# Twelve load slots, three joint first and last units, and one table of timed steps in a hybrid decoder layer

### What does this kernel compute?

```python
h = rms_norm(x, norm_g)
q, k, v, g_attn, xr, g_lru, m_attn, m_lru = split(h @ w_in)      # x: 512 x 2048, w_in: 2048 x 10240
q, k = rms_norm(q, q_norm_g), rms_norm(k, k_norm_g)              # 8 heads of 128
ya = moba_attention(q, k, v) * silu(g_attn)                      # causal; 2 blocks of 256 keys
xr = causal_depthwise_conv(xr, conv_w, conv_b)                   # 4 taps
r, i = sigmoid(xr @ w_r + b_r), sigmoid(xr @ w_i + b_i)          # 8 blocks of 128
yb = scan(h_t = a_t h_{t-1} + sqrt(1 - a_t^2) i_t x_t, a = sigmoid(lam)^(8 r)) * silu(g_lru)
merged = sigmoid(m_attn) * (ya @ w_up_attn) + sigmoid(m_lru) * (yb @ w_up_lru)
x = x + merged @ w_out
x = x + (p @ w_ple) * sigmoid(rms_norm(x, ple_norm_g) @ w_ple_gate + b_ple_gate)
```

### What does the change do?

Three more slots for loads are open from the start (12 for 9), one more in the lru area, and the slots called late lie in the front of `act` and open once the last unit's first half has been used. The first three units take their first halves, then their second halves; their pieces are issued beside the loads of x, which alternate with those of weights. Eight group slabs follow. The last three units also go first halves first. Behind them stand 18 group slabs instead of 14, and none between the v slabs. A small calculation places every step by an assumed time, and all engines walk this one list; TensorE's steps can now stand between quarters of a unit slab. The padded rows of the convolution and the gate weights have two buffers, and the low part of the convolved rows is computed on VectorE instead of GpSimd.

```diff
-SPLIT_LEAD = 5
-FILL_SLABS = 14
-V_SLABS = 1
+FIRST = 3
+JOINT = 3
+FIRST_FILL = 8
+FILL_SLABS = 18
+V_SLABS = 0
 LAST_FILL = 3
...
-    units = [("unit", u, s) for s in range(2) for u in range(2)]
-    units += [("unit", u, s) for u in range(2, len(UNITS)) for s in range(2)]
-    gaps = len(units) - 4
+    slabs += [("unit", u, s) for s in range(2) for u in range(FIRST)]
+    last = len(UNITS) - JOINT
+    units = [("unit", u, s) for u in range(FIRST, last) for s in range(2)]
     early = len(between) - FILL_SLABS - V_SLABS * (KC - 1) - LAST_FILL
+    fill(FIRST_FILL)
     for i, unit in enumerate(units):
         slabs.append(unit)
-        if i >= 3:
-            fill(early * (i - 2) // (gaps + 1))
+        fill(FIRST_FILL + (early - FIRST_FILL) * (i + 1) // len(units))
+    slabs += [("unit", last + u, s) for s in range(2) for u in range(JOINT)]
     fill(taken + FILL_SLABS)
...
-LOADS = ([("x", 0), ("w", 0), ("w", 1)] + [("x", i) for i in range(1, XT_SLABS // 2)] + [("w", 2), ("w", 3)]
-         + [("x", i) for i in range(XT_SLABS // 2, XT_SLABS)] + [("w", w) for w in range(4, NW)])
+LOADS = [("x", 0), ("w", 0), ("x", 1), ("w", 1), ("x", 2), ("w", 2), ("x", 3), ("x", 4), ("w", 3), ("x", 5), ("w", 4),
+         ("x", 6), ("w", 5), ("x", 7)] + [("w", w) for w in range(6, NW)]
...
+PIECES = {"unit": 4, "rows": PAIR, "group": 1, "v": 1}
+PIECE_US = {"unit": 1.45, "rows": 2.9, "group": 0.95, "v": 0.95}
+PE_US = {"rstd": 1.9, "gates": 1.5, "q_turn": 0.7, "gl_turn": 0.7, "scores": 1.9, "probs_turn": 0.7, "ya_turn": 0.7,
+         "m_turn": 0.7, "x1_turn": 0.7, "x1_sum": 0.4}
+START_US, RSTD_US, CHAIN_US, SPLIT_US = 9.5, 40.0, 12.0, 9.0
...
+    def unit_done(u, t):
+        kind, h = UNITS[u]
+        if kind == "xr":
...
+            conv.append(max([take + 0.8] + [c + CHAIN_US for c in conv[-1:]]))
+            at(take, "xr_take", n)
+            at(conv[n], "conv", n)
+            at(conv[n] + 3.2, "xc_split", n)
+            at(conv[n] + 5.1, "gates", n)
...
+    for i, w in enumerate(SPLIT_SLABS[FIRST * PAIR:], FIRST * PAIR):
+        when = max(end[SPLIT_SLABS[i - SPLITS]] + 0.2, start[w] - SPLIT_US)
+        add(when, "hi", w)
+        add(when + 1.1, "lo", w)
...
-STAGES = 9
-YB_AT = later(LAST_LRU, 22)
-SOFT_AT = later(LAST_UNIT, 14)
-AREAS = [("stage", STAGES, None, None), ("lru", 5, YB_AT, None), ("late", 8, LAST_UNIT, None),
+STAGES = 12
+YB_AT = slab_at(STEP_AT["yb", 0])
+SOFT_AT = slab_at(STEP_AT["probs_turn", QUAD - 1])
+AREAS = [("stage", STAGES, None, None), ("lru", 6, YB_AT, None), ("late", 8, LAST_HALF, None),
...
-            xr_pad = area.enter_context(nc.sbuf_tensor("xr_pad", [P, 4 + SEQ], F32))
+            xr_pad = area.enter_context(nc.sbuf_tensor("xr_pad", [P, 2, 4 + SEQ], F32))
...
-            for w in range(len(STEPS)):
-                for name, n in STEPS[w]:
-                    if name == "xc_split":
-
+            for name, n in SEQUENCE:
+                    if name == "wg":
                         pool.wait_ge(wg_hi_ready, n + 1)
...
-                        pool.wait_ge(xc_hi_ready, n + 1)
-                        pool.tensor_tensor(xc_lo, xc[:, :], xc_hi.bitcast(F32), ALU.subtract).then_inc(xc_split, 1)
...
+                    if name == "xc_split":
+                        dve.wait_ge(xc_hi_ready, n + 1)
+                        dve.tensor_tensor(xc_lo, xc[:, :], xc_hi.bitcast(F32), ALU.subtract).then_inc(xc_split, 1)
```

More of the change, by code:

```diff
@@ L56 @@
 UNITS = [("xr", h) for h in range(HEADS)] + [("k", half * QUAD + i) for i in range(QUAD) for half in range(2)]
+K_ORDER = [u for u, (kind, h) in enumerate(UNITS) if kind == "k"]
+XR_ORDER = [u for u, (kind, h) in enumerate(UNITS) if kind == "xr"]
 GROUPS = [("gl", 0), ("q", 0), ("ml", 0), ("ml", 1), ("ga", 0), ("ma", 0), ("ma", 1), ("ple", 0), ("ple", 1),
@@ L60 @@
 CHUNKS = {"q": KC, "gl": KC, "ga": KC, "ml": KC, "ma": KC, "ub": HEADS, "ua": HEADS, "ple": PC, "out": KC, "gate": KC}
-FILL_SLABS = 14
-V_SLABS = 1
+GROUP_OF = {name: g for g, name in enumerate(GROUPS)}
+XT_SLABS = KC // PAIR
+FIRST = 3
[3 more added lines that the diff above has]
+V_SLABS = 0
 LAST_FILL = 3
@@ L77, in fill @@
         taken = max(taken, upto)
-    units = [("unit", u, s) for s in range(2) for u in range(2)]
-    units += [("unit", u, s) for u in range(2, len(UNITS)) for s in range(2)]
-    gaps = len(units) - 4
+    slabs += [("unit", u, s) for s in range(2) for u in range(FIRST)]
+    last = len(UNITS) - JOINT
+    units = [("unit", u, s) for u in range(FIRST, last) for s in range(2)]
     early = len(between) - FILL_SLABS - V_SLABS * (KC - 1) - LAST_FILL
+    fill(FIRST_FILL)
     for i, unit in enumerate(units):
         slabs.append(unit)
-        if i >= 3:
-            fill(early * (i - 2) // (gaps + 1))
+        fill(FIRST_FILL + (early - FIRST_FILL) * (i + 1) // len(units))
+    slabs += [("unit", last + u, s) for s in range(2) for u in range(JOINT)]
     fill(taken + FILL_SLABS)
-    for i in range(KC // PAIR + 1):
-        if i < KC // PAIR:
+    for i in range(XT_SLABS + 1):
+        if i < XT_SLABS:
             slabs.append(("rows", i, 0))
@@ L105 @@
 GROUP_END = {g: w for w, (kind, g, k) in enumerate(SLABS) if kind == "group" and k == CHUNKS[GROUPS[g][0]] - 1}
-GROUP_START = {g: w for w, (kind, g, k) in enumerate(SLABS) if kind == "group" and k == 0}
 ROWS_AT = {i: w for w, (kind, i, s) in enumerate(SLABS) if kind == "rows"}
 V_AT = {k: w for w, (kind, k, s) in enumerate(SLABS) if kind == "v"}
-GROUP_OF = {name: g for g, name in enumerate(GROUPS)}
-LAST_LRU, LAST_UNIT = UNIT_END[HEADS - 1], UNIT_END[len(UNITS) - 1]
+LAST_UNIT = UNIT_END[len(UNITS) - 1]
+LAST_HALF = SLABS.index(("unit", len(UNITS) - 1, 0))
 W_ROW = {w: i for i, w in enumerate(w for w in range(NW) if SLABS[w][0] != "rows")}
@@ L115 @@
 SPLIT_NO = {w: i for i, w in enumerate(SPLIT_SLABS)}
-SPLIT_FOR = {max(SPLIT_SLABS[i - SPLITS], SPLIT_SLABS[i] - SPLIT_LEAD): SPLIT_SLABS[i]
-             for i in range(SPLITS + 1, len(SPLIT_SLABS))}
-XT_SLABS = KC // PAIR
-LOADS = ([("x", 0), ("w", 0), ("w", 1)] + [("x", i) for i in range(1, XT_SLABS // 2)] + [("w", 2), ("w", 3)]
-         + [("x", i) for i in range(XT_SLABS // 2, XT_SLABS)] + [("w", w) for w in range(4, NW)])
-LOAD_OF = {what: i for i, what in enumerate(LOADS)}
-SLAB_US = {"unit": 5.6, "group": 0.95, "rows": 5.6, "v": 1.0}
@@ new lines, with make_pieces @@
+PIECES = {"unit": 4, "rows": PAIR, "group": 1, "v": 1}
[3 more added lines that the diff above has]
+START_US, RSTD_US, CHAIN_US, SPLIT_US = 9.5, 40.0, 12.0, 9.0
+def make_pieces():
+    half = XT_SLABS // 2
+    first = [(0, 0), (0, 1), (1, 0), (1, 1), (0, 2), (2, 0), (2, 1), (1, 2), (2, 2)]
+    first += [(u, i) for i in range(3, XT_SLABS) for u in range(FIRST)]
+    pieces = [(u + FIRST * (i // half), i % half) for u, i in first]
+    return pieces + [(w, i) for w in range(FIRST * 2, NW) for i in range(PIECES[SLABS[w][0]])]
@@ new lines, in make_sequence, with at, add, step_done @@
+def make_sequence():
+    done, coming, order = [], [], [0]
+    start, end, steps_at = {}, {}, {}
+    def at(t, name, arg=0):
+        order[0] += 1
+        coming.append((t, order[0], name, arg))
+    def add(t, name, arg):
+        done.append((t, len(done), name, arg))
+        steps_at[name, arg] = t
+    def unit_done(u, t):
+        kind, h = UNITS[u]
+        if kind == "xr":
+            n = XR_ORDER.index(u)
+            take = max(t + 0.3, rstd_at)
+            if n >= 2:
+                take = max(take, conv[n - 2] + 3.3)
+            if takes:
+                take = max(take, takes[-1] + 0.1)
+            takes.append(take)
+            conv.append(max([take + 0.8] + [c + CHAIN_US for c in conv[-1:]]))
[3 more added lines that the diff above has]
+            at(conv[n] + 5.1, "gates", n)
+        else:
+            n = K_ORDER.index(u)
+            at(t + 0.2, "k_take", n)
+            if n % 2:
+                at(t + 1.9, "scores", n // 2)
+        if u == len(UNITS) - 1:
+            for i in range(QUAD - 1):
+                at(t + 0.5 + 1.5 * i, "probs_turn", i)
+    def step_done(name, n, t):
+        if name == "rstd":
+            at(t, "root")
+        if name == "gates":
+            at(t + 0.2, "decay", n)
+            at(t + 4.4, "lru_root", n)
+            at(t + 7.2, "scan", n)
+            if n + 1 < HEADS:
+                at(t + 1.0, "wg", n + 1)
+            else:
+                at(t + 10.5, "yb")
+        if name == "scores":
+            root = max([t + 0.2] + [steps_at["exp", n - 1] + 3.2 for _ in range(n > 0)])
+            at(root, "k_root", n)
+            at(root + 7.8, "exp", n)
+            steps_at["exp", n] = root + 7.8
+            if n == QUAD - 1:
+                at(root + 11.3, "probs_turn", n)
+        if name == "probs_turn":
+            at(t + 0.2, "probs_keep", n)
+    def slab_done(w, t):
+        kind, n, s = SLABS[w]
+        if kind == "unit" and s == 1:
+            unit_done(n, t)
+        if kind == "v" and n == KC - 1:
+            at(t + 0.2, "ya")
```

(213 more changed lines are left out.)

36 lines of the change are left out of this document (14 added, 22 removed).

### Where does the old version spend its time?

The page is one execution under the profiler, slowest core; times in us unless marked ns, Lnnn a source line. Parts: engine busy times, 40 slices in busy tenths (PEclk is TensorE's granted clock), DMA queues, the critical chain, the costliest instruction groups (busy, mean ns, idle before and its releaser), DMA issues.

```text
span 582.9 us, 6606 instructions; the slowest of 8 cores (564.2 to 582.9 us)
## 1 busy us (share of the span) xinstructions
PE 508.8 (87%) x2205; PEld 283.4 (49%) x2205; DVE 182.0 (31%) x206; ACT 179.4 (31%) x225; POOL 65.2 (11%) x89
## 2 busy tenths in 40 slices
PE   2849853999999899999999999979999999767764
PEld 1636422556656465565656566327767633112210
DVE  4884425246145262333152350430111010001001
ACT  4832444553535436222241421243222000001000
POOL 1464212141112311000000000000000000000000
PEclk9989878788888788888999999979999999999799
DMA  8938533477777486897888889999999999999993
GB/s 245 285 118 242 174 109 109 153 214 215 238 195 220 132 232 214 274 334 219 254 248 247 262 254 263 293 315 331 341 317 339 331 334 326 338 327 328 340 326 130
DMA packets 41952, 148.14 MB, mean 254 GB/s; under 512 B 4800, under 2 KB 5952, under 8 KB 41920
## 3 DMA queue, kind: packets, MB, share of 16 engines
q1 hardware_dynamic: 40912, 146.80, 80.8%
q10 hardware_dynamic: 1008, 0.92, 0.5%
HBM read 147.18 MB, written 0.52 MB: 253 GB/s over the span
## 4 chain that ended last, share of the span: by engine, by line
PE 65%; DMA 9%; DVE 8%; SPq 7%; issue 4%; ACT 4%; POOL 2%; DVEq 0%; ACTq 0%; POOLq 0%
PE bank L564 24%; PE bank L554 9%; PE bank L555 8%; PE bank L556 8%; SPq L452 7%; DMA probs_stages<-w_slabs 4%; DMA stage<-w_slabs 3%; PE bank L577 3%; PE bank L590 3%; DMA stage<-xT 3%; PE bank L578 3%; PE bank L579 2%; DVE xc L951 1%; PE bank L670 1%; POOL parts L534 1%
## 5 line engine op out<-in xcount | busy, mean ns | idle before, releaser
L554 PE MATMUL bank<-act,w_hl 128*128 128x512 f32 x256 | 110.3, 431 | 20.6 <-DVE w_hl L872 15.6
L555 PE MATMUL bank<-act,w_hl 128*128 128x512 f32 x256 | 106.1, 415 | 0.0
L556 PE MATMUL bank<-act,w_hl 128*128 128x512 f32 x256 | 105.9, 414 | 0.0
L564 PE MATMUL bank<-stage,x_own 128*64 128x512 f32 x356 | 97.2, 681 | 0.0
L554 PEld LDWEIGHTS bank<-act,w_hl 128*128 128x128 f32 x256 | 52.2, 204 | 58.7 <-issue 49.1
L872 DVE TENSOR_TENSOR w_hl<-stage,w_hl 128x1024 fp32r<-128x1024 f32 x30 | 37.4, 1249 | 67.9 <-ACT w_hl L726 67.9
L556 PEld LDWEIGHTS bank<-act,w_hl 128*128 128x128 f32 x256 | 52.3, 204 | 11.3
L555 PEld LDWEIGHTS bank<-act,w_hl 128*128 128x128 f32 x256 | 52.6, 205 | 9.5
L564 PEld LDWEIGHTS bank<-stage,x_own 128*64 128x64 f32 x356 | 25.4, 152 | 52.4 <-issue 52.4
L726 ACT CAST w_hl<-stage 128x1024 fp32r<-128x1024 f32 x30 | 31.0, 1037 | 16.0 <-DMA stage<-w_slabs 13.6
L670 PE MATMUL bank<-parts,wg_hi 128*128 128x512 f32 x16 | 8.5, 533 | 20.6 <-POOL parts L534 20.6
(11 more groups left out here) (215 smaller groups left out, 562.7 us busy)
## 6 DMA issues: line engine op xcount, KB each, us to landing
stage<-w_slabs SPq DMA_DIRECT2D x151, 512.0 KB, 7.7
lru_stages<-w_slabs SPq DMA_DIRECT2D x44, 512.0 KB, 9.1
late_stages<-w_slabs SPq DMA_DIRECT2D x28, 512.0 KB, 18.8
ring_stages<-w_slabs SPq DMA_DIRECT2D x12, 512.0 KB, 19.5
stage<-xT SPq DMA_DIRECT2D x8, 512.0 KB, 8.4
probs_stages<-w_slabs SPq DMA_DIRECT2D x8, 512.0 KB, 18.7
soft_stages<-w_slabs SPq DMA_DIRECT2D x6, 512.0 KB, 18.7
late_stages<-x_rows SPq DMA_DIRECT2D x4, 512.0 KB, 14.9
```

The lines of the kernel that those rows point to most:

```text
L554: pe.matmul(dst, hi, act[:, k, 0, :], start=k == 0, stop=False)
L555: pe.matmul(dst, hi, act[:, k, 1, :], start=False, stop=False)
L556: mm = pe.matmul(dst, lo, act[:, k, 0, :], start=False, stop=k == KC - 1)
L564: mm = pe.matmul(dst[a * OWN:(a + 1) * OWN, :], own, slab[:, a * SEQ:(a + 1) * SEQ], start=k == 0, stop=last)
```

### How long did it take before?

| | |
|---|---|
| time, median of 3 runs | 573.96 us (573.88 to 575.19) |
| span of the profiled execution, slowest core (core 3) | 582.9 us |
| spans of the 8 cores in it | 564.2 to 582.9 us |
| TensorE (PE) busy | 508.8 us, 87% |
| weight loads of TensorE (PEld) | 283.4 us, 49% |
| VectorE (DVE), ScalarE (ACT), GpSimd (POOL) busy | 182.0, 179.4, 65.2 us |
| moved by DMA | 148.14 MB, mean 254 GB/s |
| chain that ended last | PE 65%, DMA 9%, DVE 8%, SPq 7% |

### What was expected?

TensorE was to bound the whole kernel: 508.8 us of work, 10.8 before the first matmul, and waits of about 10, 8, 6 and 12 make 556 us against 582.9; 27 less than 574 gives 547 us, between 536 and 562.

### Faster or slower?

Change in run time: -5.4%.

The changed kernel takes 543.43 us (541.96 to 545.34) against 573.96 us (573.65 to 576.63) on the same chip: a ratio of 0.9457, 95% interval 0.9426 to 0.9489. The slowest core's span in the profile is 540.7 us (core 7); before it was 582.9 us.

What follows compares the result with a forecast made beforehand.

Steps and rivals of the forecast that it cites:

- TensorE bounds the whole kernel: Whole kernel: load-ahead gains exceed the 28.8 us TensorE idles in the last stretch, so its work and waits make 556 us.
- the 10.8 us assumed: Kernel start: 10.8 us before the first matmul, one term of the 556 us span.
- The busy time of 508.8 us: Whole kernel: TensorE's work, 508.8 us, the largest term of the 556 us span.
- taking 27 us from 574 us: Whole kernel: a span of 556 us against 582.9 us is 27 us less; from 574 us it leaves 547 us.
- Twelve to 15 us off the start: Start: six unit slabs beside x, eight early group slabs, two padded rows and VectorE's short split take away 12 to 15 us.
- the 15.6 us for split weight slabs: Start: one of two named reasons for TensorE's idling, 15.6 us, beside 17.9 us for the convolved rows' split.
- The late slots open some 15 us earlier, and the loads can use that time.: Last units: late slots open when the three last first halves are through, some 15 us earlier, giving loads that time.
- The danger of steps out of order in the common table: Unit slabs: wrong assumed times hold ScalarE and VectorE, 1 to 2 us at each of 32, ending near 585 us.

### Why was the prediction right in its time and where its steps missed?

**The outcome.** The forecast was 547 us (536 to 562); the kernel takes 543.4 us for 574.0 us. The main cause is that TensorE idles less. On the slowest core the span less the busy time fell from 74.1 to 49.2 us; on core 0, whose busy time hardly changed (484.9 and 482.9 us), the idle time fell from 79.3 to 46.5 us and the span by 34.8 us. The largest part is the load-ahead. With 9 slots, last units one by one, late slots opened after them, 14 group slabs behind them and one behind each v slab, but all else as changed, TensorE's waits on loads are 21.4 us again, and cores at a granted clock of 0.965 or more take 543.5 us for 527.9 us: 15.6 us. Of that, 9 slots for 12 alone cost 5.4 us, and last units one by one alone cost nothing; the rest, with the eleven group slabs moved ahead in it, was not tried by itself. Undoing the start as well gives 553.0 us, 9.5 us more. The remaining 14.6 us to such cores of the kernel before (567.6 us) are in neither. With the padded rows once and the low part on GpSimd again, cores at 0.905 to 0.935 took 542.5 us for 538.2 us, so 4.3 us lie there; some 10 us, with the table of timed steps and the eight early group slabs in them, were not tried by themselves.

**"TensorE bounds the whole kernel", its idle time coming to 47 us.** This held for the sum: 49.2 us were measured. By stage the slowest core idled 24.9 us up to 105 us (forecast 20.8), 7.0 us to the last unit's end (8), 2.6 us in the next 98 us (6) and 14.6 us behind (12). The first miss is partly the first matmul, which comes at 12.6 us instead of the 10.8 us assumed. The word "bounds" held only where the clock was low. In one execution of the changed kernel with its last scores placed later, a core at 0.81 in the tail waited 1.8 us for loads and idled 45.3 us in all; a core at 1.00 waited 14.8 us for them and idled 58.4 us. With the last units one by one and 1.00 on every core, loads cost about 12 us too.

**The busy time of 508.8 us, carried over unchanged, was mis-sized.** It was 491.5 us, with the mean granted clock of the slowest core at 0.932 for 0.910; from 105 to 200 us it was 0.91 where the slowest core before had 0.80. The span fell by 42.2 us, 24.9 us from idle and 17.3 us from busy time. The profiled execution before ran some 8 us over the timed ones, so the timed gain is 30.5 us; taking 27 us from 574 us came close because the two differences largely cancel. That is luck: neither was in the sum.

**Twelve to 15 us off the start, by padded rows twice and the short split.** The size was right in its window: idle time between 15 and 105 us fell from 27.3 to 12.2 us. The reading of its causes was off, since of the 15.6 us for split weight slabs 10.8 us is the wait before the first matmul, which the sum has in a term of its own. The rest, 4.8 us, became 1.9 us (14.5 us less 12.6 us for the first). Up to 110 us the wait for the convolved rows' parts fell from 17.9 to 10.4 us, though over the whole span only from 20.6 to 17.3 us, and the 5.0 us for split x slabs, which the forecast did not name, are gone. Three units have chunks for each x slab that arrives: 33.1 us of work from 15 to 50 us for 25.7.

But this gain is not one to add to the other. With the start alone undone, two cores at 0.965 or more took 528.9 us for 527.9 us, and four at 0.905 to 0.935 took 537.4 us for 538.2 us. With the start undone one core's TensorE had begun 114 matmuls by 50 us, 698 by 200 us and 1316 by 345 us; with it kept, the same core had begun 151, 687 and 1316 (mean granted clock up to there 0.99 and 0.98). From 50 to 200 us TensorE waited 20.4 us for the convolved rows' parts with the new start and 12.8 us with the old, so most of what is saved first is waited for there. Only without the load-ahead did the start bring 9.5 us; why it holds its lead then is not shown.

**"The late slots open some 15 us earlier, and the loads can use that time."** This step failed. The DMA queue takes its orders one by one, and the small load of x1 stands behind the first v slab's load with a wait for the last scores. With the late slots open early the queue reaches it early and stands. The queue's own waits between 335 and 365 us, core 7, columns: releaser, us in total, times, longest:

```profile
SPq L558 <- PE bank L795: 23.0, 1, 23.0
```

With the last units one after the other that wait was 7.4 to 8.0 us, and the kernel was no slower but 2.6 us faster on cores at 0.965 or more (525.3 us for 527.9), and 535.3 us in time on a chip that took 596.5 us before. The slots brought about what they should: 9 slots for 12 alone cost 5.4 us, and three slabs at 325 GB/s are an estimate of 4.8 us.

**The danger of steps out of order in the common table did not come.** After 110 us the slowest core waits for no split weight slab.

**What the forecast did not have: the clock behind the joint units.** From 365 to 480 us the granted clock was 0.81 on all 8 cores when the changed kernel was run again, and 0.93 to 0.95 in its first profile, where 0.81 came and went. Over the profiled executions it was below 0.96 on 34 of the 48 cores of kernels with joint last units and on none of the 32 of changed kernels without; there it was 0.99 or more. It isn't a matter of this place alone: the kernel before had 0.80 from 130 to 200 us on four of its cores. In time, cores of the changed kernel at 0.905 to 0.935 took 538.2 us, those at 0.965 or more 527.9 us, so about 10 us of the gain are given back. The episode follows 2.6 us of idle time at the last scores, on most cores with a stretch at 0.50 of some 4 us and a return to 1.00 between; on one core of the kernel run again it came without the 0.50. A try to fill that gap by placing the scores later moved the wait (3.7 us, for a bank) instead of taking it away: two cores of eight fell to 0.81 and six did not. Which part of the joint units does it stays open.

The Trainium skill, "TensorE: Matmul & The Clock Gate", part 1, tells of a peak-current limiter that takes a whole die to 13/16 of the clock once three of its cores run dense matmuls, and holds it while the load lasts. The level agrees with the 0.81 here, and the long hold of the kernel run again too. That all four cores of a die fall together does not: with the scores placed later, cores 2 and 3 were at 0.81 while 0 and 1 of the same die had 1.00 under the same load. Nor does the condition: with the last units one by one all eight cores were busy for 97% or more of 365 to 480 us, at 0.99 to 1.00.

### What carries over to other kernels?

Where a late stage is short of loads and an early one short of TensorE time, moving loads ahead across the boundary pays (15.6 us here, for three slots and eleven slabs), but follow the one queue in its order: a small load that waits for a late step stopped all slabs behind it for 23.0 us. Undo each of two gains alone as well as both: here the second was worth 9.5 us or nothing, depending on the first. Read the granted clock by stage before and after, since this denser kernel lost some 10 us of its gain to the clock with no row of waits to show it. When a profiled execution and the timed ones differ by more than the effect of a term, size the gain from cores at one clock.

### What did the runs show of the hardware?

- The granted clock of TensorE took three values around the last scores: 1.00 (2.4 GHz), 0.50 (1.2 GHz) for some 4 us behind a wait of 2.6 us in dense work, and 0.81 between the two for over 115 us. Where 0.81 followed, it began some 4 to 10 us after the clock had come back to 1.00; on one core it came with no stretch at 0.50.
- The 0.81 came by pairs of cores (0 and 1, 2 and 3, and so on), not by die, and not in each execution: over six executions of the changed kernel on one chip, the cores at full clock took 524.3 to 532.2 us and those at 0.905 to 0.935 took 533.1 to 541.8 us.
- With the DMA engines at a share of 1.00 a core loaded 333 GB/s over 115 us. In the tail TensorE can use a slab of 0.52 MB in 0.88 us (10.52 us for 12 before the change), which would be about 600 GB/s, so that only slabs loaded ahead help there.
